# One diffusion layer with an S5 mixer on eight cores: pooling projection inside the scan, one store per block of u, and the sample's Z between the output products

**Profile.** How to read it: one execution, slowest core, us unless ns; L and a number is a source line. 1 busy time by engine, 2 the same in 40 slices (tenths; PEclk the granted TensorE clock), 3 DMA queues, 4 the chain that set the end, 5 groups by cost and what they waited for, 6 DMA issues and landing times.

```text
span 1260.5 us, 20881 instructions; the slowest of 8 cores (1239.4 to 1260.5 us)
## 1 busy us (share of the span) xinstructions
PE 1030.4 (82%) x6666; PEld 525.8 (42%) x6666; DVE 763.6 (61%) x1580; ACT 505.2 (40%) x725; POOL 293.4 (23%) x308
## 2 busy tenths in 40 slices
PE   0397259096889997679998979969999799999996
PEld 0364244065434443344443445424444345444443
DVE  7897589913377889867777110557338842361167
ACT  3376478424342221278882101125215474430000
POOL 2487368701002410000006000002063200033000
PEclk9999669589899999799998978989999998999999
DMA  9895657899977688567543785499946516634524
GB/s 210 186 251 157 126 114 195 186 250 265 167 153 147 108 153 195 125 149 137 119 90 91 166 178 147 82 239 230 180 116 122 113 67 152 133 69 115 100 51 84
DMA packets 90731, 186.53 MB, mean 148 GB/s; under 512 B 48320, under 2 KB 54272, under 8 KB 82176
## 3 DMA queue, kind: packets, MB, share of 16 engines
q0 software_dynamic: 15936, 78.42, 37.0%
q1 hardware_dynamic: 58400, 92.94, 26.7%
q10 hardware_dynamic: 16288, 13.83, 3.4%
HBM read 219.29 MB, written 40.08 MB: 206 GB/s over the span
## 4 chain that ended last, share of the span: by engine, by line
PE 46%; DVE 22%; DMA 12%; issue 9%; ACT 4%; POOL 4%; DVEq 1%; SPq 1%; ACTq 0%; POOLq 0%
PE psum L859 22%; PE psum L1156 10%; PE psum L1145 5%; DVE T1S L1779 4%; DMA RS<-st 3%; DVE T1S L1776 3%; POOL W0R L749 2%; DMA vT<-v 2%; DVE RS L1783 2%; PE psum L853 2%; DVE T2S L1777 2%; DMA Cm<-cmat 2%; DMA s5wS<-u 2%; PE psum L953 2%; PE psum L944 2%
## 5 line engine op out<-in xcount | busy, mean ns | idle before, releaser
L859 PE MATMUL psum<-h2T,wring 128*128 128x512 bf16 x1024 | 224.2, 382 | 6.0 <-ACT h2T L1194 6.0
L1156 PE MATMUL psum<-wring,hid 128*128 128x512 bf16 x768 | 174.4, 390 | 7.0 <-ACT hid L1419 4.7
L859 PEld LDWEIGHTS psum<-h2T,wring 128*128 128x128 bf16 x1024 | 100.5, 98 | 128.9 <-issue 10.4
L1918 DVE TENSOR_TENSOR rl<-psum,gate 128x512 f32<-128x512 f32 x32 | 22.1, 691 | 159.7 <-PE psum L1156 147.0
L1156 PEld LDWEIGHTS psum<-wring,hid 128*128 128x128 bf16 x768 | 76.1, 100 | 102.4 <-issue 17.4
L1432 ACT ACTIVATE rl<-psum,bias 128x512 f32<-128x512 f32 x128 | 87.2, 683 | 68.7 <-PE psum L859 63.2
L714 POOL DMA_DIRECT2D wring<-w x32 | 17.1, 535 | 360.6 <-PE psum L859 235.6
L859 PE MATMUL psum<-hTP,wring 128*128 128x512 bf16 x384 | 88.3, 384 | 1.7 <-ACT ZS L1176 1.4
L1900 DVE TENSOR_TENSOR hid<-rl 128x512 bf16<-128x512 f32 x48 | 41.8, 882 | 58.9 <-ACT rl L1432 58.9
L1072 PE MATMUL psum<-vT,wring 128*128 128x512 bf16 x256 | 57.0, 386 | 12.4 <-DMA vT<-v 12.4
L1779 DVE TENSOR_TENSOR T1S<-T1S,T2S 128x128 f32<-128x128 f32 x128 | 58.2, 454 | 13.4
(11 more groups left out here) (231 smaller groups left out, 1968.1 us busy)
## 6 DMA issues: line engine op xcount, KB each, us to landing
wring<-w POOLq DMA_DIRECT2D x32, 1024.0 KB, 11.3
wring<-w_ada POOLq DMA_DIRECT2D x12, 1024.0 KB, 16.6
xsl<-xin SPq DMA_DIRECT2D x16, 512.0 KB, 10.5
xj<-xin SPq DMA_DIRECT2D x128, 64.0 KB, 2.4
x1s<-xj SPq DMA_DIRECT2D x16, 512.0 KB, 5.2
xf<-x1s SPq DMA_DIRECT2D x16, 512.0 KB, 10.6
yout<-xf SPq DMA_DIRECT2D x124, 64.0 KB, 15.7
wy<-WYb ACTq DMA_DIRECT2D x16, 256.0 KB, 3.7
```

The lines of the kernel that those rows point to most:

```text
L859: t = e.matmul(b[:], lhsT=wv[:, k, cols], rhs=rhs[:, k, ts], start=(k == 0), stop=(k == nk - 1))
L1156: t = e.matmul(b[:], lhsT=hid[:, 8 * ks + k, tb * 128:(tb + 1) * 128], rhs=wv[:, k, :], start=(ks == 0 and k == 0), stop=(ks == 3 and k == 7))
```

**Old kernel.**

| | us |
|---|---|
| median of 3 runs | 1262.42 |
| the profiled execution's own time | 1261.56 |
| its span (core 1, the slowest; the others 1239.4 to 1258.1) | 1260.5 |
| TensorE busy in the span | 1030.4 (82%) |
| VectorE busy in the span | 763.6 (61%) |
| ScalarE busy in the span | 505.2 (40%) |

**Reference program.**

```python
def s5_direction(u, s0, ..., reverse):
    bu = jnp.einsum('blgh,gph->blgp', uf, b_bar)          # Z of the kernel
    a = jnp.broadcast_to(lam_bar, bu.shape)
    _, s = lax.associative_scan(_combine, (a, bu), reverse=reverse, axis=1)
    y = jnp.einsum('blgp,ghp->blgh', s, c_mat).real + d * uf   # Y of the kernel
    return y, s[:, last]

def token_mixer(h, s0_f, s0_b, grid_w, lp):
    z = h @ lp['w_in'] + lp['b_in']
    u_a, u_b, g_a, g_b = ...                              # stages ua, ub, ga, gb
    y_f, sf = s5_direction(u_a, s0_f, ..., reverse=False)
    y_b, sb = s5_direction(u_a, s0_b, ..., reverse=True)
    v = jax.nn.gelu(y_f + y_b)
    v = v * jax.nn.sigmoid(v @ lp['w_glu'] + lp['b_glu'])
    ya = v @ lp['w_proj_a']
    yb = pool_mix(u_b, lp['w_pool'], lp['pool_scale'], grid_w) @ lp['w_proj_b']
    merged = jax.nn.sigmoid(g_a) * ya + jax.nn.sigmoid(g_b) * yb
    return merged @ lp['w_out'] + lp['b_out'], sf, sb

def trunk_layer(x, mod, ...):
    h = layer_norm(x) * (1.0 + mod[:, 1]) + mod[:, 0]
    x = layer_norm(ALPHA * x + mod[:, 2] * token_mixer(h, ...), ln1_g, ln1_b)
    h2 = layer_norm(x) * (1.0 + mod[:, 4]) + mod[:, 3]
    f = jnp.square(jax.nn.relu(h2 @ w_mlp1 + b_mlp1)) @ w_mlp2 + b_mlp2
    return layer_norm(ALPHA * x + mod[:, 5] * f, ln2_g, ln2_b), sf, sb
```

**Patch.** The pooling projection `ub` of the prompts is computed before `Y` instead of between its blocks; VectorE writes its tiles between rounds 25 to 33 of the scan. `u` is stored as it lies in SBUF, one transfer per block, and the loads of `u` do the new layout instead (256-byte pieces). `Z` of the sample comes between the blocks of `Y`, one block behind, with input buffers of its own (`s5z`). The sample's last two row tiles of `x` get places of their own in the weight ring, so that they are loaded with the others; statistics, scales and normalisation of the sample move earlier on VectorE and ScalarE. The scan writes its first product straight into the next slot of `RP` and waits for the stores of `WZT` (`wz_out`) only at round 4. Weight tiles are reordered and loads of the gated stage's weights come before the loads of `v`.

```diff
-NXA = 8
+NXA = 10
 KB = 1024
-XSLOT = tuple(range(8)) + tuple(range(6)) + (0, 1)
+XSLOT = tuple(range(8)) + tuple(range(6)) + (8, 9)
+XSEM = tuple(range(8)) + tuple(range(8))
...
-    banks, turn = (0, 1, 2, 3, 4, 5, 6, 7), 0
+    use("ub", 0, 0, 8)
+    banks, turn = (0, 1, 2, 3, 4, 5), 0
     for gb in range(8):
+        if gb == 4:
+            banks, turn = (0, 1, 2, 3, 4, 5, 6, 7), 0
         use("Y", 0, 2 * gb, 2 * gb + 2)
-        use("ub", 0, gb, gb + 1)
+        if gb:
+            use("Z", 1, 4 * gb - 4, 4 * gb)
+    use("Z", 1, 28, 32)
     for gb in range(8):
-        use("Z", 1, 4 * gb, 4 * gb + 4)
         pooling(0, gb, gb + 1)
...
         def store_u(hf, ct):
             e.wait_ge(*free_at("ua", hf, 2 * ct + 1))
-            v = dr.u[hf, ct].rearrange("(j h) g n -> g h j n", h=16)
             n = 8 * hf + ct
-            for gl in range(8):
-                ld(v[gl], uaT[n % 3][16 * gl:16 * gl + 16], u_out[n % 3])
+            ld(dr.u[hf, ct], uaT[n % 3][:], u_out[n % 3])
 
         def load_uz(gb):
             if gb >= 3:
                 e.wait_ge(*full_at("Z", 0, 4 * (gb - 3) + 3))
-            e.wait_ge(u_out[gb % 3], 128 * (gb // 3 + 1))
-            ld(Uz[gb % 3][:], dr.u[0, gb], uz_in[gb % 3])
+            e.wait_ge(u_out[gb % 3], 16 * (gb // 3 + 1))
+            ld(Uz[gb % 3][:], chunk_rows(dr.u[0, gb]), z_in[gb % 3])
...
-            ld(sw[:, 2], dr.u[hf, gb], s)
+            ld(sw[:, 2], chunk_rows(dr.u[hf, gb]), s)
 
         def load_z(gb):
-            e.wait_ge(*(full_at("Y", 0, 2 * (gb + 4) + 1) if gb < 4 else full_at("Z", 1, 4 * (gb - 4) + 3)))
-            ld(s5w[0][gb % 4][:, 0:2], dr.wz[gb], s5w_in[gb % 4])
-            ld(s5w[0][gb % 4][:, 2], dr.u[1, gb], s5w_in[gb % 4])
+            if gb >= 5:
+                e.wait_ge(*full_at("Y", 0, 2 * (gb - 1) + 1))
+            ld(s5z[gb][:, 0:2], dr.wz[gb], z_inputs(gb)[0])
+            ld(s5z[gb][:, 2], chunk_rows(dr.u[1, gb]), z_inputs(gb)[0])
...
         for i in range(3):
-            e.wait_ge(u_out[i], (768, 640, 640)[i])
+            e.wait_ge(u_out[i], (96, 80, 80)[i])
         e.wait_ge(g_step, 64)
         for gb in range(4):
             load_y(0, gb)
+        e.wait_ge(*full_at("w0", 0, 15))
+        e.wait_ge(*full_at("A", 1, 15))
+        for gb in range(5):
+            load_z(gb)
         for gb in range(8):
             if gb + 4 < 8:
                 load_y(0, gb + 4)
-            if gb >= 4:
-                load_z(gb - 4)
+            if 5 <= gb + 1 < 8:
+                load_z(gb + 1)
             store_v(0, gb)
-        for gb in range(4, 8):
-            load_z(gb)
-        e.wait_ge(w0_in, 1024)
-        ld(dr.w0, W0R[:], w0_out)
-        e.wait_ge(*full_at("Y", 0, 15))
+            if gb == 6:
+                e.wait_ge(w0_in, 1024)
+                ld(dr.w0, W0R[:], w0_out)
+        e.wait_ge(*full_at("Z", 1, 19))
         ld(RS[:, 0], dr.st0, lam_bub_st_in)
...
             e.wait_ge(v_out[gb % 2], 128 * (gb // 2 + 1))
+            e.wait_ge(*full_at("Z", 1, 4 * (0, 0, 1, 1, 1, 2, 2, 2)[gb] + 3))
             e.dma_start(out=vT[0][:, gb, :], in_=dr.v[0, gb].rearrange("p j n -> p (j n)")).then_inc(v_in_q, 16)
...
             g_block(sub)
+            if sub == 7:
+                load_to(8)
             if sub == 9:
-                load_to(7)
                 e.dma_start(out=bandP[:].rearrange("p a b c -> p (a b c)"), in_=dr.c_bandp).then_inc(identb_band_in, 16)
                 e.dma_start(out=bandS[:].rearrange("p a b -> p (a b)"), in_=dr.c_bands).then_inc(identb_band_in, 16)
                 e.dma_start(out=wpool[:].rearrange("p a b -> p (a b)"), in_=dr.w_pool[0]).then_inc(identb_band_in, 16)
-            if sub == 11:
-                load_to(9)
         e.wait_ge(*free_at("A", 1, 15))
+        load_to(tile_no[0, "ub"] + 1)
         for blk in range(8):
             gather(blk)
-        load_to(tile_no[0, "glu", 1] + 1)
+        load_to(tile_no[0, "pb", 0] + 1)
         for gb in range(8):
             load_v(gb)
...
         ada2(1)
+        ub(0, hT[0], 0, 8)
         for gb in range(8):
             y(0, gb, gb + 1)
-            ub(0, hT[0], gb, gb + 1)
+            if gb:
+                z(1, gb - 1)
+        z(1, 7)
         for gb in range(8):
-            z(1, gb)
             pooling(0, gb, gb + 1)
...
-        for q in range(12, 14):
-            ln_stats(q)
-        for j in (25, 27, 29, 31):
-            z_out(0, j)
-        for i in range(2, 4):
-            e.wait_ge(wz_out[i], 32)
-        ch.ready()
-        ch.last = None
-        ch.done(e.tensor_copy(out=AAp, in_=AA[:]))
-        ch.done(e.tensor_copy(out=BBp, in_=BB[:]))
-        ch.done(e.memset(RP[:, 0], 0.0))
+        for q in range(8, 11):
+            scales("A", 1, q % 8)
+        ln_stats(12)
+        z_out(0, 25)
+        z_out(0, 27)
+        ln_stats(13)
+        z_out(0, 29)
+        z_out(0, 31)
         ch.ready()
         for j in range(32):
             e.wait_ge(*free_at("Z", 0, j))
@@ -1721,44 +1744,56 @@
                 for h, c, gs in steps:
                     if c:
                         e.wait_ge(scan_p[h], 4 * c)
-                    e.tensor_tensor(out=T1P[:, :, :, gs], in0=RP[:, c % 8, :, :, gs], in1=Ab[:, :, :, gs], op=ALU.mult).then_inc(scan_p[h], 1)
+                    if h == 0 and c == 4:
+                        for i in range(2, 4):
+                            e.wait_ge(wz_out[i], 32)
+                    if c >= 7 and (c + 1) % 4 == 0:
+                        e.wait_ge(kept_p[h], (c + 1 - 8) // 4 + 1)
+                    e.tensor_tensor(out=RP[:, (c + 1) % 8, :, :, gs], in0=RP[:, c % 8, :, :, gs], in1=Ab[:, :, :, gs], op=ALU.mult).then_inc(scan_p[h], 1)
                 for h, c, gs in steps:
                     e.tensor_tensor(out=T2P[:, :, :, gs], in0=RP[:, c % 8, ::-1, :, gs], in1=Bbc[:, :, :, gs], op=ALU.mult).then_inc(scan_p[h], 1)
                 for h, c, gs in steps:
                     e.wait_ge(scan_p[h], 4 * c + 2)
-                    e.tensor_tensor(out=T2P[:, :, :, gs], in0=T1P[:, :, :, gs], in1=T2P[:, :, :, gs], op=ALU.add).then_inc(scan_p[h], 1)
+                    e.tensor_tensor(out=T2P[:, :, :, gs], in0=RP[:, (c + 1) % 8, :, :, gs], in1=T2P[:, :, :, gs], op=ALU.add).then_inc(scan_p[h], 1)
                 for h, c, gs in steps:
                     e.wait_ge(scan_p[h], 4 * c + 3)
-                    if c >= 7 and (c + 1) % 4 == 0:
-                        e.wait_ge(kept_p[h], (c + 1 - 8) // 4 + 1)
                     e.tensor_tensor(out=RP[:, (c + 1) % 8, :, :, gs], in0=T2P[:, :, :, gs], in1=zslot(c, 0)[:, :, :, gs], op=ALU.add).then_inc(scan_p[h], 1)
 
         scan_p_rounds(0, 1)
-        for q in range(8, 14):
-            scales("A", 1, q % 8)
-        scan_p_rounds(1, 6)
+        scales("A", 1, 3)
+        scales("A", 1, 4)
         ln_stats(14)
+        scan_p_rounds(1, 2)
+        scales("A", 1, 5)
         ln_stats(15)
-        scan_p_rounds(6, 7)
+        scan_p_rounds(2, 3)
         scales("A", 1, 6)
         scales("A", 1, 7)
-        scan_p_rounds(7, 32 + P_LAG)
+        scan_p_rounds(3, 25)
         ada2(0)
         ada2(1)
+        e.wait_ge(hs_out, 16)
+        e.wait_ge(*full_at("ua", 1, 15))
+        for tb in range(8):
+            scan_p_rounds(25 + tb, 26 + tb)
+            ub(0, tb, tb + 1)
+        scan_p_rounds(33, 32 + P_LAG)
```

More of the change, by code:

```diff
@@ L127, in weight_tiles @@
     t += [(("ua", w), dr.w_ua[w], 4096) for w in range(2)]
+    t += [(("ada", w), dr.w_ada[w], 4096) for w in range(4, 6)]
     t += [((0, "ub"), dr.w_ub[0], 4096)]
-    t += [(("ada", w), dr.w_ada[w], 4096) for w in range(4, 6)]
     for hf in range(2):
@@ L236, in bank_order @@
     banks, turn = (0, 1, 2, 3, 4, 5), 0
+    pair("w0", 4)
     use("A", 1, 0, 8)
-    pair("w0", 4)
     pair("w0", 5)
@@ L295, in build_program @@
     mp = Sbuf(nc)
+    wring_at = mp.at
     wring = mp.put("wring", [128, RING // 2], BF16)
@@ L351, in build_program @@
     WZT = [mp.put("WZT%d" % i, [128, 2, 8, 128], BF16, at((16, 20, 58, 62)[i])) for i in range(4)]
-    WZ = [mp.put("WZ%d" % i, [128, 2, 8, 8, 16], BF16, at(24 + 4 * i)) for i in range(2)]
-    xsl = [mp.put("xsl%d" % i, [128, D], F32, at((32, 36, 40, 44, 112, 116, -8, -4)[i])) for i in range(NXA)]
-    X1 = mp.put("X1", [128, 8, 8, 16], F32, at(48))
+    WZ = [mp.put("WZ%d" % i, [128, 2, 8, 16, 8], BF16, at(24 + 4 * i)) for i in range(2)]
+    xsl = [mp.put("xsl%d" % i, [128, D], F32, at((32, 36, 40, 44, 112, 116, -8, -4)[i])) for i in range(8)]
+    xsl += [mp.nc.alloc_sbuf_tensor_at("xsl%d" % i, [128, D], F32, offset=wring_at + (4 * i - 8) * KB) for i in range(8, NXA)]
+    X1 = mp.put("X1", [128, 8, 16, 8], F32, at(48))
     Uz = [mp.put("Uz%d" % i, [128, 8, 128], BF16, at(52 + 2 * i)) for i in range(3)]
@@ L368, in build_program @@
            [mp.put("s5wS", [128, 4, 8, 128], BF16, at(108))]]
+    s5z = [mp.put("s5z%d" % i, [128, 3, 8, 128], BF16, at(90 + 6 * i)) for i in range(5)] + s5w[0][0:3]
     RS = mp.put("RS", [128, 16, 2, 64], F32, at(108))
```

(85 more changed lines are left out.)

29 lines of the change are left out of this document (13 added, 16 removed).

**Estimate beforehand.** Between 200 and 345 us, TensorE's stand until W0R is gathered and VectorE's scan, then nearly full DMA engines, were taken to bound the kernel. 15 + 6 + 8 - 8 = 21 us less gave 1241 us, 1225 to 1259 (8 in 10).

**Effect.** The edit cost 0.56% of the run time.

| | before | after |
|---|---|---|
| median, 12 runs each, us | 1264.26 | 1268.68 |
| ratio, 95% interval | | 1.0056 (1.0034 to 1.0078) |
| profiled execution, us | 1261.56 | 1262.47 |
| its span, slowest core, us | 1260.5 | 1261.3 |

A forecast was written before the change was run, and what follows sets the result against it.

The forecast's parts named there:

- `ub` in the wait before Y: TensorE's 28.8 us stand before Y: moving 64 pooling matmuls, 16.9 us, into it takes 14 to 16 us off the path.
- The scan starts 10 to 12 us earlier: VectorE's scan of the prompts: no wait at its beginning for the WZT store landing at 146 us; 10 to 12 us.
- Y starts 6 us earlier: Start of Y: earlier scan and gather, net of 5.5 us of additions put into the scan, bring some 6 us.
- The waits before the gated stage shorten by 8 us: Before the gated stage: waits for v and the initial state, whose load took 32 us, shorten by perhaps 8 us.
- 8 us back for the small pieces: DMA, 200 to 345 us: about 7,000 more packets, at most 27 us of 16 engines; 8 us taken back.
- The way to the other side: Pieces cost their full 27 us or more, W0R comes later, 29 us lost, about 1267 us; slower by over 0.3%: 0.09.
- The order of SyncE's queue: Follow-up theory, not in the prediction: five sample-Z loads stand ahead of the first store of v; no chance given.

**Why the prediction was wrong.**

The forecast was 21 us less; the changed kernel took 1.0056 of before, some 7 us more. The main cause of the measured slowdown is the new timing of weight loads. The change issues two sets of tiles some 66 us earlier than before, each into a stretch in which TensorE waits for other transfers, and with the tiles the DMA engines are full there.

- The four tiles of the gated stage went from 301 to 235 us. With them alone put back behind the loads of v, the changed kernel took 1258.02 us, 0.9969 of before (0.9957 to 0.9981): some 11 us less. The wait of the sample's Z for its inputs, 12.2 us in the changed kernel, was then gone.
- The two modulation tiles went from 175 to 108 us. With them alone put back to 154 us it took 1263.04 us, 1.0002 of before (0.9971 to 1.0034): some 7 us less.

The prediction counted neither move. The two were not put back together; that they add up to 18 us is not shown.

The gain that was forecast failed to come for another reason, the first of these points:

- **`ub` in the wait before Y takes 14 to 16 us off the path: the largest term, and worth nothing.** With `ub` alone moved, the kernel before took 1.0027 times as long (1.001 to 1.0043), and the gated stage started 0.9 us later. The DMA engines are full (1.00) from Y's start to the gated stage with `ub` in either place, and the sample's Z behind Y waits for `u`, 12.4 us in the kernel before and 11.8 us with `ub` moved. In the changed kernel the position of `ub` has no effect: put back between the blocks it gave 1.0057.
- **The scan starts 10 to 12 us earlier: it started 1 us later.** The scan no longer waited at its beginning for the stores of `WZT`, the weights of Z, but it then waited for Z of the prompts, which ended at 147.8 us instead of 138.2, behind a load of `u` that took 24.6 us to land. That load was issued 0.4 us after the two modulation tiles. With them later, its like took at most 5.9 us on the slowest core, Z ended at 141.9 and the scan started at 144.9, 5 us before that of the kernel before and so half of what was forecast. The layout of `u` isn't the reason: on the kernel before, the layout alone left Z at 136.8 us, and with the loads of `u` in 2 KB rows in the changed kernel it still ended at 146.9.
- **Y starts 6 us earlier: near in size (4 us), by another path, and so by luck.** The scan that was to bring it didn't come earlier, and its last round came 2.5 us later. In the kernel before, Y waited for the gathered matrix `W0R`; the last gather issue came 9 us earlier, and in the changed kernel Y's first product waits on all eight cores for the kept states of the scan instead. With the modulation tiles later, the scan and Y both started 6 us earlier than in the changed kernel.
- **The waits before the gated stage shorten by 8 us: they grew.** From Y's start to the gated stage it took 84.4 us instead of 75.2, with `ub` no longer in it. SyncE issued one load in 20.5 us, the first store of v waited behind it, and Z of the sample waited up to 12.2 us for its inputs. With the gated stage's tiles out of that stretch the longest issue was 10 us, the stretch took 72.6 us at the same low clock (0.58 in both, medians of eight cores), and the gated stage came 10.7 us earlier. What the low clock costs in this stretch isn't shown. Adding 64 dense products ahead of Y's blocks, which the kernel doesn't need, left it at 84.8 us, but the clock rose from 0.58 to 0.81 and TensorE's busy time was 59.3 us against 61.2: the added work and the faster clock cancelled.
- **8 us back for the small pieces: the right size, from a unit price that was too high.** The prediction took 61 ns a packet, the queue's average. With every load of `u` read in 2 KB rows, at the same bytes and number of transfers and with the new layout left out, 14,101 packets fewer took 10.9 us less of the 16 engines (12 ns a packet), and the kernel became 8 us faster. On the kernel before, the new layout alone cost 6 us. The Trainium skill, "DMA: Bandwidth & Descriptors", Specifications, gives 512 B as the least size for full rate; these 256-byte pieces lie below it, and the trace agrees.
- **One store per block of `u` was given no term, and it is worth more than the pieces cost.** Two kernels with the changed kernel's order of work and 2 KB loads differ in the stores alone: with one store per block the time is 0.9989 of before, with eight stores of small pieces 1.0139 (1.0082 to 1.0195), some 19 us more.
- **The way to the other side** was seen as pieces that hold up `W0R`, with about 1267 us. By the prediction's own terms that sum comes out lower, since 29 us taken back leave 1262. `W0R` came earlier, and no run shows the pieces alone costing the kernel more than 8 us. The outcome lay on that side for another reason.

The order of SyncE's queue was a rival and is a small part. With the loads for the sample's Z spread between the blocks, the gated stage came 4.6 us earlier and the kernel was 0.2% faster than the changed one, within the intervals.

Two things stay open. The low clock in the stretch behind Y's start was not priced in the changed kernel: in both kernels with dense products in that stretch it was back near 1.00 only from about 300 us on, and both had more products to do. And in the profiled execution of the changed kernel the gated stage starts 5 us late and makes it up (its output products start at 459.3 us, before 460.6), while the timed runs are 0.56% slower; why isn't shown. The tiles that come early may help there.

**What to carry to other kernels.**

When a change moves a prefetch earlier, look up what the critical engine waits for in the stretch it lands in: a tile that nobody waits for yet takes its transfer time from one that it does wait for, and here two such moves cost 11 and 7 us. A DMA share with room in it is no safeguard: the stretch that the modulation tiles landed in had a share of 0.57 without them and 1.00 with them. Before taking dense products out from between small ones, look at the granted clock there: what they cost in time they may have given back to their neighbours, as here, where a small product went from 223 to 303 ns. A term of the form "busy time moved into a wait" holds only if the stage it leaves is bound by that engine, and at the same clock.

**What the runs showed of the hardware.**

- TensorE, shown busy without a gap on the small products of Y and of the sample's Z, stayed at the low level of its clock: 10.00 of 10 us busy at 0.50, in 300 to 310 and in 310 to 320 us of the changed kernel. The kernel before, with the eight products of `ub` after each block of Y, had 10.00 of 10 us at 1.00 in 270 to 280 and in 280 to 290 us.

```profile
300.00:310.00 10.00, 10.00 (x103) 8.26 (x100) 1.90 (x3) 3.54 (x7) 0.54 (x1) 0.50 0.99 257
310.00:320.00 10.00, 10.00 (x125) 8.46 (x124) 2.20 (x4) 3.29 (x6) 0.54 (x1) 0.50 0.79 223
```

- With the DMA engines full (share 1.00 and above), one DMA issue of SyncE, usually 0.3 to 0.5 us, took 20.5 us in the changed kernel and 26.1 us in the run with the modulation tiles later, and everything behind it in the queue waited as long.
- Cutting the loads of `u` into eight times as many pieces, of 256 bytes, cost far less than the average per packet of SyncE's queue: 12 ns of one engine for each piece more, against 61 ns on average in the kernel before.
